# Softmax division on ScalarE, turned weights by a transposing DMA, and another order of the mixer slots

## The chip, the cores and the metric

The kernel runs on 8 NeuronCores of one Trainium2 chip. Each core takes one of the 8 prompts (2048 tokens) and 16 of the 128 sampled tokens; no data passes between the cores. The metric is the device time of the slowest core in microseconds.

## What is computed

One layer over tokens of width 1024, in three stages, each of which ends in a residual and a layer norm:

```python
h = LN1(alpha*h + 0.5*SwiGLU_1(h))                                  # D_FF = 2816
h = LN2(alpha*h + W_o[sig(ga)*(A(h) W_ao) + sig(gr)*(R(h) W_ro)])   # mixers
h = LN3(alpha*h + 0.5*SwiGLU_2(h))
```

A is attention over a sliding window of 128 tokens: 8 query heads, 2 key heads, a bias by distance, and one sink per head in the softmax. R is retention in chunks of 128 tokens with 4 heads of 128x128 state, rotary q and k, a norm per head and a swish gate. The part that the change is about:

```python
m = jnp.maximum(s.max(-1, keepdims=True), sink)
p = jnp.exp(s - m)
p = p / (p.sum(-1, keepdims=True) + jnp.exp(sink - m))
o = jnp.einsum('bnhgqs,bnshd->bnqhgd', p.astype(v.dtype), v)
```

## The kernel before

The order of every engine is written out by hand, one program for each (`pe_prog` for TensorE, `act_prog` for ScalarE, `dve_prog` for VectorE, `pool_prog` for GpSimd, `sp_prog` for the SyncE queue), and the engines wait for each other by semaphores. A name such as `pe_ro` is the part of PE's program for the step "ro".

**Feed-forward stages.** 110 units (`pe_unit`, L806) of 16 matmuls fill PSUM pairs, ScalarE takes the Silu (L1190), VectorE multiplies (L1402). Then `pe_down` (L832) makes 17 tiles of tokens, each followed by a layer norm on VectorE. At the start GpSimd issues the loads of the first weights (`pool_wup`, L591) and of the transposed input (`pool_x`, L600). Among the first units two small matmuls with seven small loads make the bias table (L1114, L1115, "the set").

**The mixer slots.** 16 slots s, one for each block of 128 prompt tokens, are software-pipelined. A step with s-1 or s-2 belongs to an earlier block. In a slot:

- *scores* (L888) fills PSUM banks 0 to 3 with this block's and the old block's scores. ScalarE copies one half to SBUF (`act_E`, L1216), VectorE lays the other half over it with a mask (`copy_predicated`, L1480), so that one 128x128 square per head holds the whole window. Only then does PE write *qk*, the projection of q and k (L958), over banks 0 and 1.
- VectorE adds the bias (L1484), takes the maximum (L1488), and two small steps (L1490, L1492) end in `d_max`. ScalarE runs eight exponentials, one per head, with their sums (L1228). VectorE makes the reciprocal (`dve_rec`, L1554 and L1556) and multiplies with it (`dve_P`, L1562) into `Pb`.
- PE turns `Pb` with eight transposes into PSUM (`pe_PT`, L929). VectorE multiplies the result by a triangle and by its complement (`dve_PT`, L1528 and L1529) into `PTm`, and PE multiplies by v (`pe_PV`, L938 and L940). ScalarE copies the output (`act_oa`, L1270).
- The rotary products on VectorE (L1520, L1521) are added by GpSimd (L684, L685) into `qk`. A transposing DMA from the SyncE queue makes `qkT` (L521). PE makes the retention scores *rs* (L908), VectorE masks them (L1500), PE adds inner and cross part, *ro* (L916, L918). VectorE takes statistics (L1534), `dve_gn` reduces them (L1540, L1543), GpSimd takes the power -0.5 (`pool_gn`, L702), `dve_gn2` ends it (L1549), ScalarE applies it (`act_on`, L1244), and GpSimd multiplies by the gate (`pool_r`, L710).
- The state goes PE *U* (L898), VectorE `dve_S` (L1510), GpSimd `Sg` (L697), ScalarE `Sb` (L1237). *vr*, *gr* and *v* are projections (L947, L965, L974), drained by ScalarE (L1257, L1252, L1266). `dve_sgr` (L1567) forms the gate.
- The columns of q and k for whole groups of tokens (*ct*, L866) are spread over the slots by `CT_SLOT`. The matmuls of the 16 old states (`pe_state`, L1016) are spread over slots 8 to 15, two in each. GpSimd issues a load of gate weights (`gw`, L664) at the start of slots 2 and 4, and six after slot 15.

**The gates.** After slot 15 come 40 gate units (L1032 to L1053), among them the last steps of blocks 14 and 15.

## Time and profile before

| | |
|---|---|
| median of 3 runs | 1467.63 us (1461.07 to 1468.4) |
| the profiled execution, its own time | 1458.77 us |
| its span, slowest core (core 7) | 1457.2 us |
| spans of the 8 cores | 1446.2 to 1457.2 us |
| PE busy | 1378.1 us (95%) |
| DVE busy | 682.1 us (47%) |
| ACT busy | 349.7 us (24%) |
| POOL busy | 285.6 us (20%) |

PE is TensorE, DVE VectorE, ACT ScalarE, POOL GpSimd, SP SyncE and SPq its DMA queue. A span goes from a core's first instruction to its last. Busy time of PE is modelled from pipelined matmuls, so a busy PE is not PE at its peak. In a row of the timeline stand the start and the duration in us, the engine, the line of the kernel, the operation with the tiles that it writes and reads, and the count; in brackets the idle time of the engine before it and what ended it.

### The profile page before, as it was taken

To read this page: it belongs to the slowest core of one execution; us is meant where nothing else is said; L and a number is where in the kernel's file an instruction comes from. 1 tells how busy PE (TensorE), PEld (TensorE's weight loads), DVE (VectorE), ACT (ScalarE), POOL (GpSimd) and SP (SyncE) were. 2 spreads that over 40 slices of the span, in tenths; PEclk is the share of its full clock that TensorE was granted. 3 is DMA by queue.
4 is the path that set the end of the run, shared out by engine and by line. 5 is a ranking of instruction groups with operands and counts; after the bars stand their busy time and mean duration, and the time that the engine had idled before them with its cause. 6 is when DMAs were issued, how large, how long until landed. Compare 5 with 4: busy or idle time off the path is not lost.

```text
span 1457.2 us, 22416 instructions; the slowest of 8 cores (1446.2 to 1457.2 us)
## 1 busy us (share of the span) xinstructions
PE 1378.1 (95%) x7991; PEld 731.3 (50%) x7991; DVE 682.1 (47%) x1161; ACT 349.7 (24%) x859; POOL 285.6 (20%) x312
## 2 busy tenths in 40 slices
PE   5999999999999987899799999989999999999996
PEld 2555555554444443465444445754655555544442
DVE  0222222225555586998853566856222222236554
ACT  1111111111111364666542222221211111100000
POOL 2010001001221133343343222410201112001111
PEclk9999999999999998999999999999999999999998
DMA  9494324403699334232259333562835556133331
GB/s 147 70 148 84 58 52 68 85 17 103 156 191 187 107 57 44 48 71 65 71 85 190 101 90 98 151 146 57 151 73 115 121 109 131 53 123 116 104 116 58
DMA packets 106013, 146.38 MB, mean 100 GB/s; under 512 B 65032, under 2 KB 68880, under 8 KB 105616
## 3 DMA queue, kind: packets, MB, share of 16 engines
q0 software_dynamic: 17024, 54.05, 22.9%
q1 hardware_dynamic: 88880, 90.90, 22.9%
q8 instruction: 66, 1.08, 0.3%
q14 instruction: 43, 0.35, 0.1%
HBM read 154.20 MB, written 32.09 MB: 128 GB/s over the span
## 4 chain that ended last, share of the span: by engine, by line
PE 88%; DVE 5%; DMA 3%; issue 2%; ACT 1%; POOL 0%; DVEq 0%; POOLq 0%; ACTq 0%; SPq 0%
PE ps L806 42%; PE ps L832 21%; PE ps L958 4%; PE ps L1032 3%; PE ps L1075 3%; PE ps L1037 3%; PE ps L1048 2%; PE ps L1053 2%; PE ps L947 1%; PE ps L965 1%; PE ps L866 1%; DMA hT<-hb 1%; DMA qkT<-qk 1%; DVE E L1480 1%; DMA hT<-xT 1%
## 5 line engine op out<-in xcount | busy, mean ns | idle before, releaser
L806 PE MATMUL ps<-hT,wup 128*128 128x512 bf16 (+2 forms) x3520 | 617.6, 338 | 18.9 <-DMA hT<-xT 16.3
L806 PEld LDWEIGHTS ps<-hT,wup 128*128 128x128 bf16 x3520 | 344.5, 98 | 290.9 <-issue 22.7
L1402 DVE TENSOR_TENSOR actT<-sg,ps 128x512 bf16<-128x512 f32 (+2 forms) x220 | 128.5, 584 | 466.5 <-ACT sg L1190 466.0
L832 PE MATMUL ps<-wdn,actT 128*128 128x512 bf16 x1408 | 304.7, 379 | 3.8 <-DVE actT L1402 2.5
L1190 ACT ACTIVATE sg<-ps 128x512 f32<-128x512 f32 (+2 forms) x220 | 113.4, 516 | 497.3 <-PE ps L806 497.3
L832 PEld LDWEIGHTS ps<-wdn,actT 128*128 128x128 bf16 x1408 | 137.4, 98 | 170.6 <-issue 5.6
L604 POOL TENSOR_TENSOR mvt<-mvt,cst 128x1 f32<-128x1 f32 x51 | 58.9, 1155 | 445.4 <-DVE mvt L1426 438.5
L1419 DVE SCALAR_TENSOR_TENSOR xr<-ps,xr 128x1024 f32<-128x1024 f32 x31 | 38.0, 1225 | 110.4 <-PE ps L832 110.4
L958 PE MATMUL ps<-w1b,hT 128*128 128x512 bf16 x256 | 61.2, 395 | 17.4 <-DVE E L1480 17.4
L722 POOL TENSOR_TENSOR mT<-ma,tb 128x512 bf16<-128x512 f32 (+2 forms) x40 | 52.2, 1307 | 110.8 <-DVE tb L1579 96.5
L1032 PE MATMUL ps<-hT,gw 128*128 128x512 bf16 (+2 forms) x320 | 63.3, 341 | 5.1 <-ACT ta L1277 4.6
L1037 PE MATMUL ps<-hT,gw 128*128 128x512 bf16 (+2 forms) x320 | 63.1, 341 | 0.0
L1075 PE MATMUL ps<-wo,mT 128*128 128x512 bf16 x256 | 57.9, 379 | 0.0
L1228 ACT ACTIVATE E<-E,sm 128x128 f32<-128x128 f32 x128 | 49.9, 392 | 29.0 <-DVE sm L1492 29.0
L591 POOL DMA_DIRECT2D wup<-f1u x22 | 12.0, 555 | 221.1 <-PE ps L806 220.3
L649 POOL TENSOR_TENSOR stS<-stS,cst 128x512 f32<-128x512 f32 x16 | 16.6, 1037 | 181.6 <-DMA stS<-st 168.5
L958 PEld LDWEIGHTS ps<-w1b,hT 128*128 128x128 bf16 x256 | 24.8, 101 | 53.1 <-issue 28.3
L1575 DVE SCALAR_TENSOR_TENSOR ma<-ta,ps 128x512 f32<-128x512 f32 (+2 forms) x40 | 23.3, 582 | 58.4 <-PE ps L1048 37.7
L1198 ACT CAST hb<-xr 128x1024 bf16<-128x1024 f32 (+1 forms) x17 | 17.8, 1047 | 136.4 <-DVE xr L1437 73.6
L1437 DVE SCALAR_TENSOR_TENSOR xr<-xr,mvt,lnb 128x1024 f32<-128x1024 f32 (+1 forms) x33 | 42.4, 1284 | 17.1 <-POOL mvt L604 17.1
L1032 PEld LDWEIGHTS ps<-hT,gw 128*128 128x128 bf16 x320 | 31.3, 99 | 30.7 <-issue 6.1
L1037 PEld LDWEIGHTS ps<-hT,gw 128*128 128x128 bf16 x320 | 31.7, 99 | 25.0
(184 smaller groups left out, 1267.8 us busy)
## 6 DMA issues: line engine op xcount, KB each, us to landing
wup<-f1u POOLq DMA_DIRECT2D x22, 512.0 KB, 7.3
wup<-f2u POOLq DMA_DIRECT2D x22, 512.0 KB, 6.0
xr<-xp SPq DMA_DIRECT2D x16, 512.0 KB, 4.9
res<-xr SPq DMA_DIRECT2D x16, 512.0 KB, 7.5
xm<-res SPq DMA_DIRECT2D x16, 512.0 KB, 4.1
res<-xm SPq DMA_DIRECT2D x16, 512.0 KB, 2.7
xr<-res SPq DMA_DIRECT2D x16, 512.0 KB, 3.7
yp<-xr SPq DMA_DIRECT2D x15, 512.0 KB, 2.6
```

Of the source, the lines that this page charges most:

```text
L604: e.tensor_tensor(out=mvt[:, 3:4], in0=mvt[:, 2:3], in1=cst[:, C_MH:C_MH + 1], op=ALU.pow).then_inc(sem("g_rstd"), 1)
L722: e.tensor_tensor(out=mT[g][:, dt, 0:n], in0=ma[v % 2][:, 0:n], in1=tb[v % 2][:, 0:n], op=ALU.add).then_inc(sem("g_m"), 1)
L806: ins = e.matmul(ps[:, b + half, 0:n], lhsT=wup[(j + 2) % 6][:, kc, half, :], rhs=hT[g][:, kc, :], start=(kc == 0), stop=(kc == 7))
L832: ins = e.matmul(ps[0:n, 2 * (i % 3) + dh, :], lhsT=actT[g][:, j, lc:lc + n], rhs=wdn[:, j, dh * 512:(dh + 1) * 512], start=(j == 0), stop ...
L958: ins = e.matmul(ps[:, b, :], lhsT=hT[g][:, kc, lc:lc + 128], rhs=w1b[:, kc, 128 + b * 512:640 + b * 512], start=(kc == 0), stop=(kc == 7))
L1032: ins = e.matmul(ps[:, 0, 0:n], lhsT=gw[dt][:, kc, :], rhs=hT[g][:, kc, :], start=(kc == 0), stop=(kc == 7))
L1037: ins = e.matmul(ps[:, 1, 0:n], lhsT=gw[dt][:, 8 + kc, :], rhs=hT[g][:, kc, :], start=(kc == 0), stop=(kc == 7))
L1075: ins = e.matmul(ps[0:n, 4 + dh, :], lhsT=mT[g][:, kc, lc:lc + n], rhs=wo[:, kc, dh * 512:(dh + 1) * 512], start=(kc == 0), stop=(kc == 7))
L1190: e.activation(out=sg[u % 3][:, 0:n], in_=ps[:, 2 * pair_of(f, u), 0:n], func=AF.Silu).then_inc(sem("a_silu"), 1)
L1228: e.activation(out=E[s % 2][:, h, :], in_=E[s % 2][:, h, :], func=AF.Exp, bias=sm[:, s % 2, 1, h:h + 1], accum_out=sm[:, s % 2, 2, h:h + 1])
L1402: e.tensor_tensor(out=actT[g][:, j, :], in0=sg[u % 3][:, 0:n], in1=ps[:, 2 * pair_of(f, u) + 1, 0:n], op=ALU.mult).then_inc(sem("d_act"), 1)
L1437: e.scalar_tensor_tensor(out=h, in0=h, scalar=mvt[0:n, 3:4], in1=lnw[1][0:n], op0=ALU.mult, op1=ALU.add).then_inc(sem("d_h"), 1)
```

## The change

It moves the division to ScalarE (`act_P`, eight `activation` with the reciprocal as scale), makes the turned weights by a DMA transpose into a new SBUF tile `PT`, masks them from there, and reorders the steps of a slot on all engines. It also moves the set from unit 7 to unit 15, makes GpSimd wait for the first weight load before it issues the next ones, delays `pool_r` until `d_max` of the current slot, moves three groups of *ct*, and merges two semaphores of the last tile. The core of the diff:

```diff
-for _g, _slots in ((1, (0, 0, 1, 2, 3)), (2, (4, 4, 5, 6, 7)), (3, (8, 8, 8, 9, 9)), (4, (9, 10, 10, 11, 11))):
+for _g, _slots in ((1, (0, 0, 1, 2, 3)), (2, (4, 4, 5, 5, 6)), (3, (7, 7, 8, 8, 9)), (4, (9, 10, 10, 11, 11))):
...
+        PT = Z.alloc("PT", [128, 8, 128], BF16)
...
+        def sp_PT(e, k):
+            e.wait_ge(sem("a_P"), k + 1)
+            if k:
+                e.wait_ge(sem("d_PT"), k)
+            e.dma_start_transpose(out=PT[:], in_=Pb[:].rearrange("p a b -> p (a b)")).then_inc(sem("t_PT"), 16)
...
                 if s >= 1:
                     sp_qkT(e, s - 1)
+                    sp_PT(e, s - 1)
...
             pool_x(e, 0)
+            e.wait_ge(sem("ld_up0"), 16)
             for j in (1, 2, 3):
...
         def pool_r(e, k):
             e.wait_ge(sem("a_on"), k + 1)
-            e.wait_ge(sem("d_sgr"), k + 1)
+            e.wait_ge(sem("d_max"), min(k + 3, 16))
...
-        def pe_PT(e, k):
...
-            for i in range(8):
-                ins = e.transpose(out=psT16[5][:, i * 128:(i + 1) * 128], in_=Pb[:, i, :], identity=identb[:])
-            ins.then_inc(sem("p_PT"), 1)
...
-            for u in range(7):
+            for u in range(15):
                 pe_unit(e, 0, u)
...
                 pe_scores(e, s)
-                if s >= 2:
-                    pe_ro(e, s - 2)
                 if s == SMP_SLOT + 2:
                     pe_sampled_qkT(e)
+                if s > ST_SLOT:
+                    pe_state(e, 2 * (s - ST_SLOT) - 1, s)
+                if s >= 2:
+                    pe_PV(e, s - 2)
                 for _ in CT_SLOT[s]:
                     pe_ct(e, nct)
                     nct += 1
-                if s >= 2:
-                    pe_PV(e, s - 2)
                 pe_proj_qk(e, s)
+                pe_proj_gr(e, s)
                 if s >= 1:
+                    pe_U(e, s - 1)
                     pe_rs(e, s - 1)
                 pe_proj_vr(e, s)
                 if s >= ST_SLOT:
-                    pe_state(e, 2 * (s - ST_SLOT))
-                pe_proj_gr(e, s)
+                    pe_state(e, 2 * (s - ST_SLOT), s)
                 if s >= 1:
-                    pe_U(e, s - 1)
-                    pe_PT(e, s - 1)
-                if s >= ST_SLOT:
-                    pe_state(e, 2 * (s - ST_SLOT) + 1)
+                    pe_ro(e, s - 1)
                 pe_proj_v(e, s)
...
             for h in range(8):
-                if h == 4:
-                    act_vr(e, s)
-                    if s >= 2:
-                        act_Sb(e, s - 1)
-                    act_tg(e, s)
                 e.activation(out=E[s % 2][:, h, :], in_=E[s % 2][:, h, :], func=AF.Exp, bias=sm[:, s % 2, 1, h:h + 1],
...
+        def act_P(e, s):
+            e.wait_ge(sem("d_rec"), s + 1)
+            if s:
+                e.wait_ge(sem("t_PT"), 16 * s)
+            for h in range(8):
+                ins = e.activation(out=Pb[:, h, :], in_=E[s % 2][:, h, :], func=AF.Copy, scale=sm[:, s % 2, 0, h:h + 1])
+            ins.then_inc(sem("a_P"), 1)
...
+                if s >= 1:
+                    act_P(e, s - 1)
                 for _ in CT_SLOT[s]:
                     act_ct(e, nct)
                     nct += 1
                 if s >= 2:
                     act_oa(e, s - 2)
+                    act_Sb(e, s - 1)
                     act_on(e, s - 2)
                 act_exp(e, s)
+                act_tg(e, s)
+                act_vr(e, s)
                 act_v(e, s)
...
             e.copy_predicated(out=x[:], mask=m, data=old).then_inc(sem("d_E"), 1)
             if s >= 2:
-                dve_gn2(e, s - 2)
+                dve_gn(e, s - 2, own)
             e.wait_ge(sem("d_E"), s + 1)
             own.done(e.tensor_tensor(out=x[:], in0=x[:], in1=Bcomb[:], op=ALU.add))
+            if s >= 2:
+                dve_gn2(e, s - 2)
             own.wait()
...
-            e.tensor_tensor(out=PTm[:, 0, :, :], in0=pt, in1=trib[:, 0, :].unsqueeze(1).to_broadcast([128, 8, 128]), op=ALU.mult)
+            e.tensor_tensor(out=PTm[:, 0, :, :], in0=PT[:], in1=trib[:, 0, :].unsqueeze(1).to_broadcast([128, 8, 128]), op=ALU.mult)
...
-        def dve_P(e, s):
...
             for s in range(16):
-                if s >= 2:
-                    dve_stats(e, s - 2, own)
-                if s >= 1:
-                    dve_rec(e, s - 1, own)
-                if s >= 2:
-                    dve_gn(e, s - 2, own)
                 dve_E(e, s, own)
-                if s >= 1:
-                    dve_P(e, s - 1)
                 dve_rot(e, s)
                 if s >= 1:
                     dve_scm(e, s - 1)
                     dve_S(e, s - 1)
                 dve_sgr(e, s)
+                dve_rec(e, s, own)
                 if s >= 1:
                     dve_PT(e, s - 1)
+                    dve_stats(e, s - 1, own)
```

## Rows read from the trace of the kernel before

**Rows 1.** Busy time by stage (count), last three: granted PE clock, DMA share, GB/s.

```profile
501.20:742.75 241.55, 206.61 (x1476) 115.55 (x1476) 200.50 (x379) 147.18 (x494) 89.07 (x79) 0.96 0.28 55
```

**Rows 2.** The longest of PE's waits in the slots: us in total, times, longest.

```profile
PE ps L958 <- DVE E L1480: 17.4, 11, 2.8
```

**Rows 3.** Timeline of slot 7, from its scores to those of slot 8.

```profile
607.24 0.61 PE L888 MATMUL ps<-kaT,qaT 64*128 64x256 bf16 x8 [0.78 <-DVE sgr L1567]
...
610.26 1.29 DVE L1480 COPY_PREDICATED E<-pmask,ps 128x1024 f32<-128x1024 int32 x1
...
611.70 1.23 DVE L1484 TENSOR_TENSOR E<-E,Bcomb 128x1024 f32<-128x1024 f32 x1
...
611.81 3.61 PE L958 MATMUL ps<-w1b,hT 128*128 128x512 bf16 x16 [1.12 <-DVE E L1480]
...
615.08 0.17 DVE L1492 TENSOR_TENSOR sm<-sinkb,sm 128x8 f32<-128x8 f32 x1
...
616.40 1.22 DVE L1520 TENSOR_TENSOR rA<-ps,rot 128x1024 f32<-128x1024 f32 x1
...
617.47 1.15 ACT L1257 ACTIVATE vrb<-ps,cst 128x128 bf16<-128x128 f32 x4 [0.41 <-PE ps L947]
...
621.00 0.61 PE L888 MATMUL ps<-kaT,qaT 64*128 64x256 bf16 x8 [0.78 <-DVE sgr L1567]
```

**Rows 4.** Timeline of slot 4: its scores, qkT, the gw load, rs, scores of slot 5.

```profile
554.75 0.61 PE L888 MATMUL ps<-kaT,qaT 64*128 64x256 bf16 x8 [0.78 <-DVE sgr L1567]
...
556.00 1.22 SPq L521 DMA_TRANSPOSE qkT<-qk  x1
...
556.15 0.64 POOL L664 DMA_DIRECT2D gw<-wg  x1
...
571.07 0.58 PE L908 MATMUL ps<-qkT 128*128 128x128 bf16 x4 [7.59 <-DMA qkT<-qk]
...
579.69 0.61 PE L888 MATMUL ps<-kaT,qaT 64*128 64x256 bf16 x8 [0.78 <-DVE sgr L1567]
```

**Rows 5.** Timeline of PE: scores of slots 12 and 13, qk of slot 13.

```profile
679.36 0.61 PE L888 MATMUL ps<-kaT,qaT 64*128 64x256 bf16 x8
...
693.92 0.61 PE L888 MATMUL ps<-kaT,qaT 64*128 64x256 bf16 x8
...
698.80 5.30 PE L958 MATMUL ps<-w1b,hT 128*128 128x512 bf16 x16 [2.76 <-DVE E L1480]
```

**Rows 6.** Busy time of two us of slot 13; the columns are those of rows 1.

```profile
700.00:702.00 2.00, 2.00 (x6) 0.67 (x5) 1.84 (x2) 0.42 (x2) 1.26 (x1) 0.50 0.00 0
```

**Rows 7.** Three lines over all slots: ns min/median/max, then first and last start.

```profile
L1490 DVE TENSOR_TENSOR sm<-sm,nsink x16: 168/626/1202, 506.9 to 732.2; 128x8 f32<-128x8 f32 x16
...
L702 POOL TENSOR_TENSOR gmv<-gmv,cst x16: 1019/1020/1969, 529.2 to 767.8; 128x4 f32<-128x4 f32 x16
...
L1529 DVE TENSOR_TENSOR PTm<-ps,trib x16: 680/682/689, 526.6 to 761.4; 128x1024 bf16<-128x1024 bf16 x16
```

**Rows 8.** Timeline of VectorE after slot 15.

```profile
744.45 1.23 DVE L1562 TENSOR_TENSOR Pb<-E,sm 128x1024 bf16<-128x1024 f32 x1
...
746.66 0.17 DVE L1549 SCALAR_TENSOR_TENSOR gmv<-gmv 128x4 f32<-128x4 f32 x1 [0.98 <-POOL gmv L702]
```

**Rows 9.** Timeline of GpSimd at the end of slot 7.

```profile
620.24 1.27 POOL L685 TENSOR_TENSOR qk<-rA,rB 128x512 bf16<-128x512 f32 x1
621.47 1.04 POOL L697 TENSOR_TENSOR Sg<-Sst,cst 128x512 f32<-128x512 f32 x1
```

**Rows 10.** The exponentials in the page's groups: busy us, mean ns, idle before.

```profile
L1228 ACT ACTIVATE E<-E,sm 128x128 f32<-128x128 f32 x128 | 49.9, 392 | 29.0 <-DVE sm L1492 29.0
```

**Rows 11.** Landing times of all 16 issues of L521.

```profile
DMA to landing us min/median/max: 3.1/3.1/14.8
```

**Rows 12.** Timeline of the start: PE at the first unit of group 1.

```profile
34.23 10.52 PE L806 MATMUL ps<-hT,wup 128*128 128x512 bf16 x48 [1.86 <-DVE actT L1402]
```

**Rows 13.** Landing of group 1's input, issued (L600) at 4.9 and 5.4 us.

```profile
DMA to landing us min/median/max: 25.9/27.2/28.5
```

More of the change, by code:

```diff
@@ L415, in sp_prog @@
             for i in range(4):
-                e.wait_ge(sem("st_h%d" % i), 16 * (x_total(3, i) - (1 if i == (NT - 1) % ring(2) else 0)))
-            e.wait_ge(sem("st_last"), 32)
+                e.wait_ge(sem("st_h%d" % i), 16 * (x_total(3, i) + (1 if i == (NT - 1) % ring(2) else 0)))
             for name in ("st_kws", "st_vws", "st_kn", "st_vn", "st_kwp", "st_vwp", "st_sp"):
@@ L556, in sp_mixer @@
             sp_qkT(e, 15)
+            sp_PT(e, 15)
             sp_rT(e, 14)
@@ L715, in pool_m @@
             if v == 2:
-                e.wait_ge(sem("d_P"), 16)
+                e.wait_ge(sem("a_P"), 16)
             if g in (2, 3) and dt == 0:
@@ L862, in pe_ct @@
                     e.wait_ge(sem("a_v"), s)
-                if bank == 5 and s >= 2:
-                    e.wait_ge(sem("d_PT"), s - 1)
+                if bank == 5 and s > SMP_SLOT + 2:
+                    e.wait_ge(sem("a_sqT"), 1)
             for kc in range(8):
@@ L1005, in pe_sampled_qkT, with pe_state @@
             ins.then_inc(sem("p_sqT"), 1)
-        def pe_state(e, b):
+        def pe_state(e, b, s):
             e.wait_ge(sem("ld_st%d" % (b % 2)), 16 * (b // 2 + 1))
@@ L1013, in pe_state @@
                 e.wait_ge(sem("a_ct"), ct_until(ST_SLOT - 1))
+            e.wait_ge(sem("a_v"), s)
+            e.wait_ge(sem("a_ct"), ct_until(s if b % 2 == 0 else s - 1))
             for h in range(4):
@@ L1116, in pe_prog @@
             e.wait_ge(sem("set_done"), 1)
-            for u in range(7, NU):
+            for u in range(15, NU):
                 pe_unit(e, 0, u)
@@ L1142, in pe_prog @@
                 if s >= ST_SLOT:
-                    pe_state(e, 2 * (s - ST_SLOT))
-                pe_proj_gr(e, s)
+                    pe_state(e, 2 * (s - ST_SLOT), s)
                 if s >= 1:
-                    pe_U(e, s - 1)
-                    pe_PT(e, s - 1)
-                if s >= ST_SLOT:
-                    pe_state(e, 2 * (s - ST_SLOT) + 1)
+                    pe_ro(e, s - 1)
                 pe_proj_v(e, s)
-            pe_ro(e, 14)
+            pe_state(e, NS - 1, 16)
             for what, i in order_gates():
@@ L1283, in act_prog @@
         def act_prog(e):
-            for u in range(7):
+            for u in range(15):
                 act_unit(e, 0, u)
@@ L1290, in act_prog @@
             e.copy(out=biasx[:], in_=ps[:, 7, 0:128]).then_inc(sem("set_done"), 1)
-            for u in range(7, NU):
+            for u in range(15, NU):
                 act_unit(e, 0, u)
@@ L1325, in act_prog @@
                     e.copy(out=ksb[:], in_=kaT[:, SEQ:SEQ + NS]).then_inc(sem("a_qs"), 1)
-                if s == 15:
-                    e.wait_ge(sem("p_so"), NS)
-                    e.copy(out=oTs[:], in_=ps[:, 4, 384:512]).then_inc(sem("a_oTs"), 1)
+            act_P(e, 15)
+            e.wait_ge(sem("p_so"), NS)
+            e.copy(out=oTs[:], in_=ps[:, 4, 384:512]).then_inc(sem("a_oTs"), 1)
             late = None
@@ L1523, in dve_PT @@
         def dve_PT(e, k):
-            e.wait_ge(sem("p_PT"), k + 1)
+            e.wait_ge(sem("t_PT"), 16 * (k + 1))
             if k:
                 e.wait_ge(sem("p_PV"), k)
-            pt = psT16[5].rearrange("p (h q) -> p h q", q=128)
-            e.tensor_tensor(out=PTm[:, 0, :, :], in0=pt, in1=trib[:, 0, :].unsqueeze(1).to_broadcast([128, 8, 128]), op=ALU.mult)
-            e.tensor_tensor(out=PTm[:, 1, :, :], in0=pt, in1=trib[:, 1, :].unsqueeze(1).to_broadcast([128, 8, 128]), op=ALU.mult).then_inc(sem("d_PT"), 1)
+            e.tensor_tensor(out=PTm[:, 0, :, :], in0=PT[:], in1=trib[:, 0, :].unsqueeze(1).to_broadcast([128, 8, 128]), op=ALU.mult)
+            e.tensor_tensor(out=PTm[:, 1, :, :], in0=PT[:], in1=trib[:, 1, :].unsqueeze(1).to_broadcast([128, 8, 128]), op=ALU.mult).then_inc(sem("d_PT"), 1)
         def dve_stats(e, k, own):
@@ L1556, in dve_rec @@
             e.reciprocal(out=q[:, 0, :], in_=q[:, 0, :]).then_inc(sem("d_rec"), 1)
-        def dve_P(e, s):
-            e.wait_ge(sem("d_rec"), s + 1)
-            if s:
-                e.wait_ge(sem("p_PT"), s)
-            e.tensor_tensor(out=Pb[:], in0=E[s % 2][:], in1=sm[:, s % 2, 0, :].unsqueeze(2).to_broadcast([128, 8, 128]), op=ALU.mult
-                            ).then_inc(sem("d_P"), 1)
         def dve_sgr(e, s):
@@ L1659, in dve_prog @@
             own = Own(e)
-            for u in range(4):
+            for u in range(12):
                 dve_unit(e, 0, u)
@@ L1668, in dve_prog @@
             e.tensor_tensor(out=pmask[:], in0=cset[:, S_TRI:S_TRI + 128], in1=ident, op=ALU.subtract).then_inc(sem("d_set"), 1)
-            for u in range(4, NU):
+            for u in range(12, NU):
                 dve_unit(e, 0, u)
@@ L1692, in dve_prog @@
                     dve_sampled_dot(e, own)
-            dve_stats(e, 14, own)
-            dve_rec(e, 15, own)
             dve_gn(e, 14, own)
-            dve_P(e, 15)
             dve_gn2(e, 14)
```

22 lines of the change are left out of this document (7 added, 15 removed).

## The prediction

> **What bounds the kernel now.** I read the stages first. The feed-forward stages keep PE busy almost without a gap. The mixer slots do not: in 241.55 us PE works 206.6, VectorE 200.5, ScalarE 147.2 [rows 1]. The longest of PE's waits there is VectorE's: 17.4 us for the predicated copy before qk [rows 2]. The timeline shows why. From scores to scores slot 7 takes 13.76 us [rows 3], and along VectorE's queue I find only about 0.5 us without work in it. VectorE's queue sets the slot; ScalarE and PE have gaps.
>
> Two dearer spots stand out. In slot 4 the transposing DMA of qkT was issued 0.15 us before a load of gate weights, and rs waited 7.59 us for it; that slot took 24.9 us [rows 4]. In slot 13 PE stood 2.76 us and then ran qk in 5.30 us where slot 7 needed 3.61 [rows 3, 5], at a granted clock of 0.50, the lower of its two levels [rows 6].
>
> So I judge the change by one question: how long is a slot on VectorE's queue afterwards, and does another chain become longer? I count from c, the start of the predicated copy (L1480).
>
> **What VectorE loses.** `dve_P` goes. Between L1492 at 615.08 and L1520 at 616.40 [rows 3] nothing else ran, and without it L1520 could follow after 0.18: 1.14 us less. L1490, a step on 128x8, has a median of 0.63 us against 0.17 at best [rows 7]; it is long where `pool_r` runs beside it. With `pool_r` held until `d_max`, 0.46 us go.
>
> **What VectorE gains in waits.** After slot 15 `dve_gn` was followed directly by a VectorE pass with both inputs in SBUF (L1562), and POOL's power of -0.5 (L702) took the 1.97 us of rows 7 where its median is 1.02; `dve_gn2` waited 0.98 us for it [rows 8]. The new `dve_E` makes this pattern in each slot from 2 on: the bias add, also with two SBUF inputs, follows `dve_gn` directly, with `dve_gn2` behind it. So +0.98 us, less 0.24 of handover gaps that the old order had around `dve_gn2`: +0.74. The bounds are 0, if POOL gets in first, and 1.2, the whole pass.
>
> The chain to `d_max`: copy 1.3, `dve_gn`'s small steps 0.5 (moved here, no new work), bias add at c+1.8. From there to L1492 it was 615.08 - 611.70 = 3.38 us [rows 3]; less 0.46 and plus 0.74, c+5.7, and its end c+5.85. The two rotary passes, 1.13 apart, end at c+8.1 (qk, started at c+1.6 and 3.61 long, is in time). Retention mask and state follow, 0.6 each, to c+9.3.
>
> ScalarE now runs all 8 exponentials, 0.39 each [rows 10], and the sink's before tanh: from c+6.0 to c+9.2. Tanh of 128x512 I estimate at 0.6, half of the four quarter passes that took 1.15 [rows 3], so c+9.8. `dve_sgr` waits for it: +0.63. The old waits and gaps before `dve_S` and before the statistics go, since U and ro come earlier in PE's order: -0.61.
>
> `dve_rec` adds two SBUF columns at c+10.5. POOL's two rotary sums, 1.27 each, run from c+8.4 to c+10.9, and `Sg`, 1.04, after them [rows 9]. By the behaviour of L1490 the add waits until 10.9: +0.4. The masks L1528 and L1529 looked free. They take 0.68 each today with one input from PSUM [rows 7], 0.6 apart, and I keep that (bounds: 0.5, and 1.2, the f32 pass of L1484). But now both inputs are in SBUF and `Sg` has just begun, so the first one waits: +0.6. Statistics, 0.8, end the slot.
>
> Sum: 13.76 - 1.14 - 0.46 + 0.74 + 0.63 - 0.61 + 0.4 + 0.6 = **13.9 us a slot**, with 12.3 (no collision at all) and 15.0 (masks at 1.2 each) as ends. An ordinary slot gains nothing.
>
> The Trainium skill, page "SBUF — State Buffer", section "Who interferes with whom", says that a VectorE instruction with two SBUF inputs and a GpSimd one that reads SBUF exclude each other, and that the first to issue keeps the other out for its whole length. By that rule all three collisions happen, as in the sum. Rows 7 and 8 agree with it for VectorE behind POOL and for POOL behind VectorE.
>
> **The other queues.** ScalarE's new work is eight 128x128 passes. Four with a scale take 1.15 us [rows 3], so about 2.2 us; at the exponential's 0.39 it would be 3.1. They run from c-1.0, behind `act_E`, to c+1.2. The ct step waits for PE until c+2.2; ct, oa and Sb, 0.6 each, end by c+4.0. The step on waits for `dve_gn2` until c+4.3 anyway and is done at c+5.8, just before `d_max`. So the division is covered with about 1 us to spare; beyond that each 0.1 us counts. ScalarE's share becomes (147 + 35)/226, 81%. Scores of the next slot need vr drained: c+9.8 + 1.15 + 0.2 = c+11.1. Scores, `act_E` and handovers add 1.9: the next copy could start at c+13.0, under 13.9.
>
> PE loses eight small transposes a slot behind VectorE's pace: no gain. But PV now stands before the ct steps and needs the masks, which end 0.8 us before the next c. So PV runs from c-0.5 to c+0.2. One ct of 512 columns is half of L958's 3.61: qk then starts at c+2.0, harmless. With two (slots 4 and 5 in the new table) qk ends at c+7.3 and the rotary pass waits 1.5 us: +3.0 us in all. The pairs of slots 7 to 11 are narrow and fit.
>
> The SyncE queue gets `sp_PT` before the rot load and rT. Pb is ready at c+1.2 and needed turned at c+11.3. A transpose of the same size lands 3.1 us after issue at the median [rows 11]: 7 us of slack. In slots 8 to 14 the load of the odd old state waits for `pe_state`, moved into the next slot. qkT is queued behind it, issued about c+13; it lands by the next c+2.5 and is needed at +7.3. `pool_r` ends at c+7.3, before the rotary sums at 8.4.
>
> **Where the gain is.** qkT(3) no longer waits for ro(2) in slot 4. It is issued at the end of slot 3, one `Sg` ahead of the gate weights, and has 10 us until rs. So slot 4's 24.9 us become 13.9 + 1.5. PT(1) and PT(3) are issued amid those loads; I allow 1 us together. Slots 8 to 15 took 14.6 us (679.36 to 693.92) [rows 5] or more, because U stood behind state steps and VectorE waited for it; it no longer does. PV cuts the idle stretches, so the runs at half clock should go.
>
> Sum: 1.6 to the first copy, 13 for slot 0, 14 distances of 13.9 = 194.6, +0.5 for the sampled step, +3.0, +1, and 12.3 from c of slot 15 to the first gate: 226. Against 241.6: **-16 us**.
>
> **The rest.** The start: PE's 1.86 us before group 1 is named a wait for VectorE [rows 12], but the input was issued at 5.4 and landed 28.5 us later [rows 13], at 33.9, just before 34.2. That is a DMA, and moving the set does not touch it. The set costs PE the same at unit 15. Holding back the next weights leaves the same bytes ahead of group 1: 0, with +1.5 (an empty queue) and -1.9 (that whole wait) as ends. The merged semaphores change nothing.
>
> The profiled execution took 1458.77 us (span 1457.2), 0.6% under the median 1467.63. -16 makes it 1443; I forecast the median, 1451. A measurement of this kernel can tell about 0.5% (7 us) from no change.
>
> **The rivals.**
> *The collisions hardly occur.* If POOL gets in between and the masks miss `Sg`, the slot is bound by the chain over the exponentials, 12.4 us: 14 x 1.5 = 21 us more, 1430. For it: the margins are tenths of a us. Against: rows 8, the same order of steps. Chance 0.22.
> *The masks from SBUF are slow.* At 1.2 us each a slot takes 15.0: 14 x 1.1 = 15 us given back, 1466. For it: both inputs in SBUF is new. Against: they are bf16, at 0.68 today. Chance 0.15.
> *The turned weights come late (slower).* `sp_PT` is issued at c+1.3; beyond 10 us of landing VectorE waits at L1528, and each us counts in 15 slots. From 11.1 us on the gain is gone. At 12 us it is -16 + 30 = +14, 1482; rows 11 show 14.8 once. For it: two transposes a slot now share the queue with state loads. Against: the median of 3.1. Chance 0.11.
> The Trainium skill, page "VectorE: DVE Perf Modes", section "The three transpose paths", gives 1309 ns for one 128x128 transpose by DMA and 390 by TensorE, and prefers TensorE where PSUM will do. Eight by that figure are an estimate of 10.5 us, just over the 10 us at which VectorE begins to wait; rows 11 show 3.1 for the same eight squares.
>
> **How the numbers follow.** The forecast has 0.52; its own range, from the ends of the start and a few tenths a slot, is 1440 to 1461. The range 1431 to 1465 reaches to the first rival and nearly to the second. Faster: the forecast but for its upper edge, and the first rival, 0.71. Same: the second rival and that edge, 0.17. Slower: the third and a little for a later cover lost on ScalarE, 0.12.
>
> **What would show it.** Right: slots near 13.9 us apart, L702 near 1.97 in the slots, L1549 after a wait of 1 us, the first mask or L1554 stretched beside POOL, no wait of rs in slot 4, qk at 3.61 throughout. Wrong: slots at 12.4, masks over 1 us, or L1528 waiting for PT in more than slots 2 and 4.

## The result, and the profile after

The changed kernel took 1458.4 us (median) where the kernel before took 1465.3 us in the runs beside it: **ratio 0.9965, 95% interval 0.9951 to 0.9979**, some 5 us faster. The forecast was 16 us faster. The sign held and the size did not.

The stage that the change touches runs from the first scores to the first gate matmul. On the slowest core of each profile it went from 241.5 us (core 7) to 236.0 (core 6); as a mean of the eight cores, from 239.2 to 236.9. The forecast had 226. The two slowest cores flatter the change: core 7 had the longest stage of the eight before, core 6 the shortest after. The mean span of a core fell by 4.1 us, 2.3 of them in this stage and 1.7 in the gate stage behind it, which the forecast did not price. The stage of the changed kernel in one row (columns as in [rows 1]):

```profile
500.76:736.75 235.99, 204.75 (x1357) 112.17 (x1357) 191.74 (x365) 179.20 (x618) 102.72 (x79) 0.94 0.39 73
```

VectorE lost work (191.7 us against 200.5 in [rows 1]) and ScalarE gained 32. The clock granted to TensorE is the first thing out of place: 0.94 as a mean. PE's waits in this stage (us in total, times, longest):

```profile
PE ps L938 <- DVE PTm L1538: 15.0, 13, 2.0
PE ps L899 <- ACT vrb L1260: 6.2, 8, 1.2
PE ps L958 <- DVE E L1488: 5.9, 5, 1.3
PE ps L1003 <- POOL qk L701: 2.1, 1, 2.1
```

The wait for the predicated copy, 17.4 us in [rows 2], is down to 5.9. A new one has taken its place: PV (L938), for the masked weights, 1.8 to 2.0 us in nearly every slot from 2 on. Slot 7, the slot shown in [rows 3], from each engine's timeline:

```profile
602.79 1.07 DVE L1563 TENSOR_TENSOR sm<-sm 128x8 f32<-128x8 f32 x1
...
603.80 1.04 POOL L707 TENSOR_TENSOR Sg<-Sst,cst 128x512 f32<-128x512 f32 x1
...
603.94 0.61 PE L899 MATMUL ps<-kaT,qaT 64*128 64x256 bf16 x8 [0.59 <-ACT vrb L1260]
...
604.14 1.25 DVE L1537 TENSOR_TENSOR PTm<-PT,trib 128x1024 bf16<-128x1024 bf16 x1
605.31 0.68 DVE L1538 TENSOR_TENSOR PTm<-PT,trib 128x1024 bf16<-128x1024 bf16 x1
...
606.35 0.41 PE L938 MATMUL ps<-PTm,vtok 128*64 128x512 bf16 x2 [1.80 <-DVE PTm L1538]
...
606.72 1.29 DVE L1488 COPY_PREDICATED E<-pmask,ps 128x1024 f32<-128x1024 int32 x1
...
608.67 3.62 PE L958 MATMUL ps<-w1b,hT 128*128 128x512 bf16 x16
...
608.68 1.90 POOL L712 TENSOR_TENSOR gmv<-gmv,cst 128x4 f32<-128x4 f32 x1 [3.84 <-DVE gmv L1552]
...
610.68 0.17 DVE L1558 SCALAR_TENSOR_TENSOR gmv<-gmv 128x4 f32<-128x4 f32 x1 [0.98 <-POOL gmv L712]
...
612.38 0.17 DVE L1502 TENSOR_TENSOR sm<-sinkb,sm 128x8 f32<-128x8 f32 x1
...
616.57 0.69 DVE L1569 SCALAR_TENSOR_TENSOR sgr<-sgr,ps 128x512 f32<-128x512 f32 x1 [0.39 <-ACT sgr L1255]
...
617.17 0.61 DVE L1563 TENSOR_TENSOR sm<-sm 128x8 f32<-128x8 f32 x1
...
617.73 0.61 PE L899 MATMUL ps<-kaT,qaT 64*128 64x256 bf16 x8 [0.65 <-ACT vrb L1260]
```

Three things are to be seen. The slot is 617.73 - 603.94 = 13.79 us long. The small steps meet GpSimd where the sum put them: the reciprocal's add (L1563) takes 0.61 us at the end of this slot (617.17; the 1.07 at 602.79 ends slot 6, where the clock had fallen), the first mask (L1537) 1.25 beside Sg, GpSimd's power (L712) 1.90 beside the bias add, with VectorE waiting 0.98 for it. And PE stands 1.80 us ahead of PV with all its other work of the slot queued behind.

Slot 7 is one of the good ones. The slots of the two kernels, scores to scores, on the cores of the two profiles (7 and 6; of slot 15 the time to the gate), with the granted clock of each slot after:

```
slot     0    1    2    3    4    5    6    7    8    9   10   11   12   13   14   15
before 12.5 12.5 14.4 14.1 24.9 13.8 13.8 13.8 14.6 14.6 14.6 14.6 14.6 16.6 14.6 17.7
after  12.5 12.4 15.9 14.4 15.6 17.2 15.3 13.8 15.7 13.8 14.0 13.9 15.0 16.1 14.9 15.6
clock  1.00 1.00 0.89 1.00 1.00 0.90 0.89 1.00 0.89 1.00 1.00 1.00 0.89 0.79 0.89 1.00
```

Slot 4 gave 9.4 us and slots 9 to 11 some 0.7 each. Slots 2, 5, 6 and 8 took 7.5 us back, and all of them have a clock under 1.00; on this core the clock fell before only in 4, 13 and 15. Not every gap brings a fall: PE stood as long ahead of PV in slots 3, 4 and 7 (1.80 to 1.91 us), and there the clock stayed at 1.00. What decides between them no run shows. Slot 13 shows what such a fall does. First PE's and VectorE's lines, then two windows inside qk:

```profile
692.38 0.41 PE L938 MATMUL ps<-PTm,vtok 128*64 128x512 bf16 x2 [0.56 <-DVE PTm L1538]
...
694.24 6.42 PE L958 MATMUL ps<-w1b,hT 128*128 128x512 bf16 x16 [1.23 <-DVE E L1488]
...
700.84 1.23 DVE L1530 TENSOR_TENSOR rA<-ps,rot 128x1024 f32<-128x1024 f32 x1 [2.31 <-PE ps L958]
```

```profile
694.00:696.00 2.00, 1.76 (x5) 0.68 (x6) 1.57 (x6) 1.18 (x3) 1.34 (x1) 0.50 0.82 175
696.00:698.00 2.00, 2.00 (x6) 0.63 (x5) 1.32 (x2) 1.02 (x3) 0.56 (x1) 0.50 0.66 130
```

PE had run eight state steps of one column each (L1018, 1.02 us), and then waited 0.56 us ahead of PV and 1.23 us ahead of qk. Then the clock was 0.50 (1.2 GHz), qk took 6.42 us instead of 3.62, and VectorE's rotary pass stood 2.31 us for it. In this way a gap of PE reaches VectorE's queue.

### The profile page after: what moved, and what is told of

Its sections match the earlier page's. It is cut to its first block, busy times and chain, and to the rows that moved or that the text cites. A ratio compares the mean times of both kernels' runs of the same rounds, so it can differ in the third digit from the quotient of the medians.

```text
span 1453.3 us, 22316 instructions; the slowest of 8 cores (1443.9 to 1453.3 us)
## 1 busy us (share of the span) xinstructions
PE 1376.6 (95%) x7863; PEld 728.0 (50%) x7863; DVE 673.3 (46%) x1145; ACT 382.7 (26%) x987; POOL 297.7 (20%) x312
## 4 chain that ended last, share of the span: by engine, by line
PE 82%; DVE 6%; issue 4%; DMA 3%; ACT 3%; POOL 1%; DVEq 0%; POOLq 0%; ACTq 0%; SPq 0%
PE ps L817 41%; PE ps L843 21%; PE ps L1034 3%; PE ps L1039 3%; PE ps L1077 3%; PE ps L958 2%; PE ps L877 2%; PE ps L1050 2%; PE ps L1055 2%; DMA hT<-xT 2%; ACT E L1222 2%; DMA hT<-hb 1%; POOL gmv L712 1%; DVE sm L1563 1%; DVE sm L1498 1%
## 5 line engine op out<-in xcount | busy, mean ns | idle before, releaser
L817 PE MATMUL ps<-hT,wup 128*128 128x512 bf16 (+2 forms) x3520 | 617.8, 339 | 18.2 <-DMA hT<-xT 17.4
L958 PE MATMUL ps<-w1b,hT 128*128 128x512 bf16 x256 | 64.8, 411 | 6.0 <-DVE E L1488 5.9
```

What stands on the lines that cost most here:

```text
L817: ins = e.matmul(ps[:, b + half, 0:n], lhsT=wup[(j + 2) % 6][:, kc, half, :], rhs=hT[g][:, kc, :], start=(kc == 0), stop=(kc == 7))
L958: ins = e.matmul(ps[:, b, :], lhsT=hT[g][:, kc, lc:lc + 128], rhs=w1b[:, kc, 128 + b * 512:640 + b * 512], start=(kc == 0), stop=(kc == 7))
```

## The experiments

Two theories stood at the start. **A:** the missing gain went to PE, which idles ahead of PV, and to the clock that falls after it. **B:** VectorE's queue with its collisions holds the slots, and the clock only follows. "Stage" below is the mean of the eight cores from the first scores to the first gate. It is the cleaner measure, because the slowest core's time also holds a stall behind the stage (at the end of this text). Each ratio is to the kernel before in the runs beside it.

```
                                     us     ratio to before, 95%     stage
before                             1465.3   1                        239.2
after                              1458.4   0.9965 [0.9951, 0.9979]  236.9
PV behind ct                       1449.4   0.9902 [0.9886, 0.9918]  229.8
filling ahead of PV                1453.4   0.9928 [0.9912, 0.9944]  234.0
norm's last step later             1458.8   0.9959 [0.9944, 0.9975]  233.9
PV behind ct and that step         1450.2   0.9898 [0.9880, 0.9916]  226.2
before, gate weights moved         1455.8   0.9956 [0.9930, 0.9983]  232.3
weights turned by TensorE          1446.9   0.9883 [0.9867, 0.9899]  222.9
division back on VectorE           1476.6   1.0086 [1.0068, 1.0104]  252.2
both edits, idle stretches filled  1434.4   0.9797 [0.9777, 0.9817]  218.5
Sg moved                           1456.8   0.9942 [0.9926, 0.9957]  231.2
filled, and Sg moved               1430.6   0.9768 [0.9754, 0.9782]  218.0
filled, weights turned by TensorE  1432.3   0.9780 [0.9766, 0.9793]  218.5
```

### PV behind the ct steps

```diff
-                if s >= 2:
-                    pe_PV(e, s - 2)
                 for _ in CT_SLOT[s]:
                     pe_ct(e, nct)
                     nct += 1
+                if s >= 2:
+                    pe_PV(e, s - 2)
```

> The changed kernel (1458.4 us, 0.9965 of the kernel before), with one thing undone: in each slot PV(s-2) stands behind the slot's ct steps again, as in the kernel before, so that TensorE has the ct matmuls while VectorE masks the turned weights. Theory A (the missing gain is TensorE's: it idles about 1.8 us ahead of PV in almost every slot, and its granted clock then falls to half in slots 2, 5, 6 and 8): the clock is 1.00 in these four slots, slots 4 and 5 also lose their late rotary, and slots 2, 4, 5, 6 and 8 (15.9, 15.6, 17.2, 15.3 and 15.7 us) come to about 14 each: 7 to 9 us less than the changed kernel, about 1450, ratio about 0.990. Slots 12 to 14 have no ct and stay at 15 to 16 us. Rival B (VectorE's queue with its three port collisions holds those slots, and the clock only follows): within 2 us of the changed kernel, 1456 to 1460. Rival C (PV behind ct makes ACT's eviction of PV, and with it the cast of the state, late): 1460 or more.

Measured: 1449.4 us, 0.9902, 9 us less than the changed kernel. Slots 4, 5, 6 and 8 are at 13.8, 14.0, 14.5 and 13.9. Slot 5 in the profile of this kernel, PE's timeline:

```profile
572.34 0.61 PE L899 MATMUL ps<-kaT,qaT 64*128 64x256 bf16 x8 [0.74 <-ACT vrb L1260]
572.89 3.63 PE L877 MATMUL ps<-hT,w1a 128*128 128x512 bf16 x16
576.44 0.41 PE L938 MATMUL ps<-PTm,vtok 128*64 128x512 bf16 x2
...
577.00 3.63 PE L958 MATMUL ps<-w1b,hT 128*128 128x512 bf16 x16
```

The changed kernel's ct in the same slot:

```profile
574.84 4.71 PE L877 MATMUL ps<-hT,w1a 128*128 128x512 bf16 x16
```

No gap before PV, ct at 3.63 us instead of 4.71, and qk starts 4.7 us after the scores instead of 8.0. Slots 2, 3 and 12 to 15 were not cured: 2 still waits 2.1 us for the sampled heads, 3 has a single ct, and the others have none to put in the gap. On three cores slots 2 and 3 took 17.0 and 15.6 us, at a clock of 0.80 and 0.89. This run shows that the place of PV cost 9 us of the time, 7.1 by the stage. It does not yet separate the late rotary from the clock.

### The idle stretch ahead of PV filled

```diff
+        def pe_fill(e, s, n):
+            ...
+            for i in range(n):
+                e.matmul(ps[:, 5 if s >= 12 else 6, :], lhsT=w1b[:, i, 0:128], rhs=w1b[:, i, 128:640], start=True, stop=True)
...
                 if s >= 2:
+                    pe_fill(e, s, 8)
                     pe_PV(e, s - 2)
+                    if s >= 12:
+                        pe_fill(e, s, 5)
```

> The changed kernel with matmuls added whose result nobody reads: 8 of 512 columns (about 1.8 us at the full clock) between the scores and PV from slot 2 on, and 5 more behind PV in slots 12 to 15. They fill the time in which TensorE waits for the masks. Theory A (the clock falls after the idle stretch ahead of PV, and that costs about 10 us of the stage): granted clock 1.00 in nearly all slots, the slots with a fall (2, 5, 6, 8, 12, 13, 14) come to within 0.5 us of their neighbours without one (13.8 to 14.0), the time is 1447 to 1452, ratio about 0.989 to 0.992, though more work is done. Rival B (the falls cost nothing, or have another cause): 1458 to 1462, as the added 1.8 us lie in time that was idle or push PV back a little. Rival C (slots 4 and 5 owe their length to PV standing ahead of three or more microseconds of ct, not to the clock): those two stay at 15.5 and above while the others fall.

Measured: 1453.4 us, 0.9928: 5 us less, with 132 matmuls more, and just short of the 1447 to 1452 expected of theory A. Slot 5 again, now with the filling (L940) and the clock of the whole slot:

```profile
572.46 1.90 PE L940 MATMUL ps<-w1b 128*128 128x512 bf16 x8
574.33 0.41 PE L948 MATMUL ps<-PTm,vtok 128*64 128x512 bf16 x2
...
574.89 3.63 PE L877 MATMUL ps<-hT,w1a 128*128 128x512 bf16 x16
```

```profile
571.92:587.64 15.72, 14.85 (x93) 7.22 (x93) 12.31 (x26) 11.88 (x40) 6.30 (x5) 1.00 0.26 50
```

PV starts when it did before (2.4 us behind the scores), yet on this core (core 3) the clock is 1.00 in all sixteen slots. Slots 5, 6, 8, 12, 13 and 14 took 15.7, 14.0, 14.0, 14.2, 14.3 and 14.2 against 17.2, 15.3, 15.7, 15.0, 16.1 and 14.9: **7.7 us, the price of the clock.** Slots 4 and 5 stayed at 15.5 and 15.7 (the expectation's rival C), so the 1.7 and 1.9 us that they are above slot 7's 13.8 are the late rotary and not the clock. In slots 9 to 11, where state steps already stood in the gap, eight matmuls were too many: 15.0 instead of 13.9, 3.3 us given away. And slot 2 was not cured everywhere. Its 2.1 us wait for the sampled heads stands ahead of the filling, and on six of the eight cores the clock fell there to 0.90 or lower and the slot took 17.2 to 18.8 us, against 15.8 to 17.0 in the changed kernel. Theory B had no change in the slots with a fall, and is out.

### The norm's last step behind the reduction

```diff
             own.done(e.tensor_tensor(out=x[:], in0=x[:], in1=Bcomb[:], op=ALU.add))
-            if s >= 2:
-                dve_gn2(e, s - 2)
             own.wait()
...
             own.done(e.tensor_reduce(out=q[:, 0, :], in_=x[:], axis=AX.X, op=ALU.max, negate=True))
+            if s >= 2:
+                dve_gn2(e, s - 2)
```

> The changed kernel with one wait moved: VectorE's last step of the norm, which waits for GpSimd's power, stands behind the row-maximum reduction and no longer ahead of it. VectorE's 0.98 us wait in each slot goes, as the power then runs beside the reduction. Theory A' (VectorE's queue alone sets the slot): 0.9 us less in each of 14 slots, about 12 us, 1446, ratio about 0.987. Rival B' (the slot is set by two queues at once: ScalarE's chain of normalization, exponentials, tanh and the eviction of vr, and TensorE's chain from PV through ct, qk, gr, rs and vr, which ends only 0.2 us before ScalarE needs it at 616.2): 0.1 to 0.3 us per ordinary slot, 1 to 4 us in all, 1454 to 1458, and VectorE shows a new wait for scores' eviction or for TensorE instead of the one removed.

Measured: 1458.8 us, 0.9959; the time is no different from the changed kernel's, and slot 7 is at 13.7. The stage is 3.0 us shorter all the same (233.9), about half of it because slot 8 is at 13.9 on seven cores and has no fall there. VectorE's waits in the stage, on the slowest core of each profile, first of the changed kernel, then of this one:

```profile
DVE rA L1530 <- PE ps L958: 16.7, 10, 3.5
DVE gmv L1558 <- POOL gmv L712: 13.8, 14, 1.0
```

```profile
DVE rA L1530 <- PE ps L958: 28.3, 16, 4.6
...
DVE gmv L1558 <- POOL gmv L712: 1.3, 1, 1.3
```

The totals are of two cores with falls in different slots. Slot 7 has none on either, and shows the exchange:

```profile
614.87 1.23 DVE L1530 TENSOR_TENSOR rA<-ps,rot 128x1024 f32<-128x1024 f32 x1 [0.89 <-PE ps L958]
```

In this slot the 0.98 us wait for the power is gone, and VectorE stands 0.89 us for qk instead. So VectorE's queue is not the only bound of an ordinary slot. The chain from the masks over PV, ct and qk to the rotary pass is as long to a tenth of a us.

### Both edits together

> Both edits at once: PV behind the ct steps, and the norm's last step behind the reduction. By theory B' of the run with the norm's step alone, TensorE's chain is shortened by the first and ScalarE's by the second, so the two together give more than their sum: slots 2 to 11 come to 12.9 to 13.3 us (from 13.8 and up), 14 to 17 us less than the changed kernel, 1441 to 1444, ratio about 0.984. If the two are independent, the gains add: about 9 plus 2, 1447. If VectorE's remaining instructions hold the slot after both, ordinary slots with ct stay at 13.5 or more and the time is 1449 or above.

The two diffs above in one kernel. Measured: 1450.2 us, 0.9898; stage 226.2, against 229.8 and 233.9 for each alone. Slots 7 to 11 are at 13.3 on six of the eight cores, so the second edit, worth 0.1 us to such a slot by itself, is worth 0.6 once PE's chain is shorter. The time shows none of it (1450.2 against 1449.4, where 1441 to 1444 were expected): the falls in slots 2, 3 and 12 to 15 differ by core, and the slowest core had the stall behind the stage as well.

### The stall of slot 4 alone, in the kernel before

```diff
-                if s in (2, 4):
-                    pool_gw(e, s // 2 - 1)
                 if s >= 2:
                     pool_gn(e, s - 2)
+                if s in (2, 4):
+                    pool_gw(e, s // 2 - 1)
```

> The kernel BEFORE with one thing moved: in slots 2 and 4 GpSimd issues the load of gate weights behind its power for the norm, some 3 us after qkT's transposing DMA was issued, where it was issued 0.15 us after it. If the stall of slot 4 (15 of 24.9 us late qkT, 20 to 25 us by core) is the collision of these two transfers, slot 4 comes to 14.0 to 15.5 on every core, the stage to about 231 to 233 and the time to 1456 to 1459, ratio 0.994 to 0.996: as much as the whole change brought. If qkT(3) is late for another reason (the transposes of before waiting for ro(2)), slot 4 stays above 20 and the ratio is 1.000.

Measured: 1455.8 us, 0.9956 [0.9930, 0.9983]. Slot 4 is at 14.3 on every core, where it was 20.0 to 24.9. SyncE's and GpSimd's lines of slot 4:

```profile
555.05 1.22 SPq L521 DMA_TRANSPOSE qkT<-qk  x1
...
557.03 1.02 POOL L702 TENSOR_TENSOR gmv<-gmv,cst 128x4 f32<-128x4 f32 x1 [1.76 <-DVE gmv L1543]
558.02 0.64 POOL L664 DMA_DIRECT2D gw<-wg  x1
```

Three us between the two issues, instead of the 0.15 of [rows 4], and rs no longer waits. **This one line gives as much as the whole change.** By the stage, the stall was worth 6.9 us; the rest of the change cost 236.9 - 232.3 = 4.6.

### The weights turned by TensorE again

```diff
+            for i in range(8):
+                ins = e.transpose(out=psT16[5][:, i * 128:(i + 1) * 128], in_=Pb[:, i, :], identity=identb[:])
+            ins.then_inc(sem("p_PT"), 1)
...
                     pe_rs(e, s - 1)
+                    pe_PT(e, s - 1)
...
-            e.tensor_tensor(out=PTm[:, 0, :, :], in0=PT[:], in1=trib[:, 0, :].unsqueeze(1).to_broadcast([128, 8, 128]), op=ALU.mult)
+            e.tensor_tensor(out=PTm[:, 0, :, :], in0=pt, in1=trib[:, 0, :].unsqueeze(1).to_broadcast([128, 8, 128]), op=ALU.mult)
```

> The changed kernel with the turn of the weights undone: TensorE transposes them again (eight small transposes behind rs), and the masks read PSUM; order, division on ScalarE and the rest stay. If the first mask's 1.25 us (0.68 in the kernel before) is the port shared with GpSimd's Sg, both masks take 0.68 here, the masks end about 0.6 us sooner, TensorE's idle time ahead of PV is about 1.2 instead of 1.8 us, and some of the falls of the clock go: 3 to 7 us less than the changed kernel, 1451 to 1455, ratio 0.991 to 0.994. If TensorE's chain holds the slot, its eight transposes (about 0.5 us) give this back: 1457 to 1460. If the DMA turn was worth something in itself (a third less PSUM traffic, free queue): above 1461.

Measured: 1446.9 us, 0.9883: 11.5 us less than the changed kernel, more than expected. The first mask in all 16 slots, with the weights in SBUF (changed kernel) and in PSUM (this one):

```profile
L1537 DVE TENSOR_TENSOR PTm<-PT,trib x16: 684/1250/1476, 525.7 to 754.3; 128x1024 bf16<-128x1024 bf16 x16
```

```profile
L1552 DVE TENSOR_TENSOR PTm<-ps,trib x16: 673/692/693, 528.3 to 746.5; 128x1024 bf16<-128x1024 bf16 x16
```

With one input in PSUM the mask never meets GpSimd. PE's wait ahead of PV fell from 15.0 us to 5.1 in five places:

```profile
PE ps L949 <- DVE PTm L1553: 5.1, 5, 1.4
```

So of the two halves of the change the other order with ScalarE's division is worth 16 us of the stage (239.2 to 222.9, 7 of them the stall of slot 4), and the DMA turn gives 14 back. Slots 4 and 5 stay at 15.4 and 15.2, with PV still ahead of two ct steps. Two things changed at once here, the mask's input and eight transposes more on PE. The run with the state's decay moved, below, tries the first by itself.

### The division back on VectorE

```diff
+        def dve_P(e, s):
+            ...
+            e.tensor_tensor(out=Pb[:], in0=E[s % 2][:], in1=sm[:, s % 2, 0, :].unsqueeze(2).to_broadcast([128, 8, 128]), op=ALU.mult
+                            ).then_inc(sem("a_P"), 1)
...
                     dve_stats(e, s - 1, own)
+                dve_P(e, s)
```

> The changed kernel with the division undone: VectorE divides again (one pass of 128x1024, 1.2 us) at the end of its slot, ScalarE does not (2.44 us less per slot). If VectorE's queue sets the slot, ordinary slots go from 13.8 to about 14.9 and the time rises by 12 to 16 us, to about 1472, ratio 1.004 to 1.007. If ScalarE's chain (norm, exponentials, tanh, vr) sets it together with TensorE's, the slot changes by under 0.4 us and the time by under 5. The masks stand ahead of the division, so TensorE's wait ahead of PV is no longer than in the changed kernel either way; 1458 plus or minus 5 then.

Measured: 1476.6 us, 1.0086: 18 us more, where 12 to 16 were expected; the stage is 15.2 us longer. Slot 7 is at 14.9, 1.1 over the changed kernel, as the forecast's 1.14 for this step has it. Slots 12 to 14 are at 17, and the slowest core's mean clock is 0.974 where it was 0.985. Adding a us to VectorE's queue lengthens the slot by a us, while taking one away shortens it by a tenth (the step of the norm, above): two chains of equal length.

### The decay of the state moved

```diff
                     pool_gn(e, s - 2)
+                    pool_Sg(e, s - 2)
...
-                if s >= 1:
-                    pool_Sg(e, s - 1)
```

> The changed kernel with one GpSimd step moved: the decay of the state (Sg, 1.04 us, two inputs in SBUF), which runs beside the first mask, stands behind the norm's power of the next slot, beside the row-maximum reduction (one input). The turn by DMA and the order of TensorE stay. Undoing the turn by DMA gave 12 us. If what the DMA turn costs is this collision (mask 1.25 instead of 0.68, in the queue ahead of PV and of the next copy), the first mask takes 0.68 here, ordinary slots come to 13.2 to 13.5, TensorE idles 1.2 us ahead of PV, and most of the 12 us come back: 1447 to 1452, ratio 0.989 to 0.992. If the gain of undoing the turn came from TensorE's eight transposes filling its queue and holding its clock, or from the transposing DMA being gone, this run stays within 3 us of the changed kernel, 1456 to 1459, though the mask is shorter.

Measured: 1456.8 us, 0.9942; stage 231.2. By the time this is the second expectation (1456 to 1459); by the stage it gives 5.7 of the 14 us that the TensorE turn gave. The expectation missed something. GpSimd's and VectorE's lines:

```profile
596.07 1.03 POOL L707 TENSOR_TENSOR Sg<-Sst,cst 128x512 f32<-128x512 f32 x1
```

```profile
596.20 0.93 DVE L1558 SCALAR_TENSOR_TENSOR gmv<-gmv 128x4 f32<-128x4 f32 x1 [0.98 <-POOL gmv L712]
...
604.30 0.69 DVE L1537 TENSOR_TENSOR PTm<-PT,trib 128x1024 bf16<-128x1024 bf16 x1
```

The mask is free (0.69 instead of 1.25), but the norm's last step, 128x4, now starts 0.13 us behind Sg and takes 0.93 instead of 0.17. VectorE's queue gained nothing: ordinary slots went from 13.8 to 14.1. All the same the stage is 5.7 us shorter. The masks end earlier against the scores, slots 4 and 6 are 0.5 to 1.4 us shorter on most cores, and PE's wait ahead of PV is 9.9 us in place of 15.0:

```profile
PE ps L938 <- DVE PTm L1538: 9.9, 11, 1.4
```

Some 1.7 us of it have nothing to do with the masks. In slot 2 the sampled heads' sums on GpSimd no longer stand behind Sg, PE waits 0.7 us for them instead of 2.1, and the slot is at 14.1 to 14.8 instead of 15.8 to 17.0. A longer ordinary slot and a shorter stage fit theory A and not B; how much of it is the clock this run does not say, as its slowest core still has a fall in six slots. As the collision only moved, the run does not show either how much of the 14 us was the collision and how much the eight transposes gave by keeping PE busy.

### Three kernels with the idle stretches filled

The first has both edits and the filling only where PE still stood (nine matmuls ahead of the sampled transposes, seven in slot 3, seven and four around PV in slots 12 to 15).

> PV behind the ct steps, the norm's last step behind the reduction, and matmuls whose result nobody reads only where TensorE still idled with these two edits: nine ahead of the sampled transposes of slot 2, seven ahead of slot 3's single ct, and in slots 12 to 15 (no ct) seven ahead of PV and four behind it. If the falls of the clock come from these idle stretches, it is 1.00 in every slot of every core: slots 2 and 3 14.3 each on all cores (14.3 to 17.0 and 14.3 to 15.6 without the filling), slots 12 to 14 14.0 each, slot 15 16.5, stage 220 to 222 on every core (223.4 to 227.8 without), 1444 to 1447, ratio 0.987 to 0.989. If the filling only takes up time, 1450 or more.

Measured: 1434.4 us, 0.9797, 10 us under the 1444 to 1447 expected. Slots 2 to 14 agree to 0.1 us on all cores, which they do in none of the kernels without filling: 14.4, 14.3, 13.7, 14.0, 14.1, then 13.3 to 13.6. The stage of its slowest core, and PE's waits there:

```profile
503.37:721.86 218.49, 204.88 (x1416) 113.84 (x1417) 185.36 (x368) 176.16 (x618) 102.38 (x79) 1.00 0.40 79
```

```profile
PE ps L899 <- ACT vrb L1277: 7.4, 10, 1.2
PE ps L968 <- DVE E L1505: 4.4, 5, 1.3
```

Against the same kernel without filling the stage is 7.7 us shorter, and the clock 1.00 throughout it. The time is 15.8 us shorter. The other 8 us lie outside it, mostly behind: from the first gate to the next up projection the slowest core needed 223.5 us here and 235.6 there, where it had the stall told at the end. Why these three kernels do not show the stall was not tried, so these 8 us are not the price of the clock in the slots.

> The run with PV behind ct, the norm's last step behind the reduction and the idle stretches filled (1434.35 us, 0.9797, slots of 13.3), with the decay of the state moved as well, so that the first mask no longer meets it. If VectorE's queue holds the slots of 13.3, they come to 12.7 to 12.9, the stage from 218.5 to 211 to 213 and the time to 1427 to 1430, ratio 0.975 to 0.977. If ScalarE's or TensorE's chain holds them by now, the gain is under 2 us: 1432 to 1435.

With Sg moved as well (filling of 9, 6, 6 and 4 matmuls): 1430.6 us, 0.9768, the fastest kernel of the study and just between its two expectations. The stage is only 0.5 us shorter, which slot 2 alone gives (13.9 instead of 14.4), and slots 7 to 11 stay at 13.3 to 13.7; the intervals of the two ratios overlap. A part of what VectorE no longer loses to the mask it loses to ScalarE's tanh. The first line is of the kernel above, the others are of this one:

```profile
DVE sgr L1586 <- ACT sgr L1272: 10.6, 14, 1.5
```

```profile
DVE sgr L1586 <- ACT sgr L1272: 14.1, 15, 1.5
DVE rA L1547 <- PE ps L968: 10.5, 13, 1.4
```

> The same edits (PV behind ct, the norm's last step behind the reduction, idle stretches filled) with the weights turned by TensorE and masked from PSUM, as in the run that undid the DMA turn. No collision of the masks; but half of the ct steps use the bank of the turned weights and wait for the masks, so slots whose first ct is of that bank keep some idle time. If the collision alone made the DMA turn dear, this is about as fast as the run above with the state's decay moved, 1427 to 1432, ratio 0.975 to 0.978. If the bank binds, slots 4 to 11 are at 13.5 or more and the time is 1434 to 1440.

With the weights turned by TensorE instead of Sg moved (8, 5, 5 and 4 matmuls): 1432.3 us, 0.9780, stage 218.5. Slot 6 is at 12.9 (14.1 in the first of the three), but slots 9 to 11 are at 13.7 (13.3). So the sums are equal (218.5 both ways) while the slots are not. With PE's gaps closed the two ways of turning come out alike, and this suggests that most of the 14 us went through PE's idle time and clock. It does not prove it, since the expectation's wait of the ct steps for the masks may hide a gain in slots 9 to 11.

## Why the prediction was partly right

**The stall of slot 4: right.** Forecast 13.9 + 1.5 = 15.4, measured 15.6, and rs waits for nothing. Undone alone it is worth 6.9 us as a mean of the cores. The forecast took core 7's 24.9, the worst of eight (20.0 to 24.9).

**The ordinary slot: right in its sum.** Forecast 13.9, measured 13.8. The wait for the power is 0.98 (+0.98 forecast before the handover gaps), the wait for tanh 0.39 (+0.63), the first mask +0.57 (+0.6), the reciprocal's add 0.61, 0.44 over its shortest of 0.16 (+0.4). In the slots made long by a fall or a late rotary, where VectorE does not wait for tanh, the add took up to 1.09. One figure on the way does not follow from its terms: 1.8 + 3.38 - 0.46 + 0.74 is 5.5 and not 5.7. With the whole 0.98 it is 5.7, and L1502 started 5.66 us behind the copy (612.38 - 606.72). The Trainium skill, page "SBUF — State Buffer", section "Who interferes with whom", lets a VectorE instruction with two SBUF inputs and a GpSimd one that reads SBUF exclude each other. The rows agree for the power, the add and the first mask, and for the 128x4 step in the run with Sg moved.

**Slots 9 to 11: right**, 14.6 to 13.9.

**The step that failed: "PV cuts the idle stretches, so the runs at half clock should go."** Its own times had this gap: the next scores end at c+11.7 (c+11.1 and 0.6), the masks let PV start at c+13.4, so PE stands 1.7 us. Measured were 1.80. The prediction charged it as a late rotary in slots 4 and 5 (+3.0; the filling shows +3.6), called it harmless elsewhere, and put the clock at nothing. But PV stands at the head of PE's slot and cuts nothing: what was PE's gap ahead of qk became its gap ahead of PV, and on the slowest core the clock fell in seven slots where it had in three. The filled kernel prices the falls in six of them at 7.7 us. Slots 2, 5, 6, 8 and 12 to 14 together are 12.8 us above 13.9 each, and the forecast had allowed 2.5 of them (sampled step, one load, slot 5's rotary): this is the 10 us between 226 and 236. The errors in the other slots cancel by luck: slot 1 was 1.5 us shorter than forecast, slots 0, 3 and 15 together some 1.7 longer.

**"VectorE's queue sets the slot": half of it.** True for added work (division back: +1.1). Not for removed work (a tenth), since PE's chain from the masks to qk is as long.

**ScalarE's division: right.** Eight passes took 2.44 us (2.2 forecast) and delayed no slot of the changed kernel.

**The turned weights: in time, and yet dear.** The DMA landed 3.5 us after issue at the median and 7.4 at worst, and no mask waited for it. So the rival "come late" did not happen. The estimate from the figure of the Trainium skill, page "VectorE: DVE Perf Modes", section "The three transpose paths", was 10.5 us for eight squares; here the measurement decides, at a third of it. The same page's section "Rules for kernel authors" has TensorE for a 128x128 transpose where PSUM will do, and the run with TensorE agrees (-11.5 us). The transfer was not the reason, as no mask waited for it. The collision of the mask is a part of it; how large a part stays open. The rival "masks from SBUF are slow" had the right instruction: the first mask was at 1.25. It was the collision that the forecast had already counted, and the second mask stayed at 0.68.

**The start: 0, right.** The down projection begins at 330.4 us as a mean of the cores before and at 330.3 after.

## What to carry to other kernels

When a step is moved to the head of an engine's queue, ask what it waits for there: everything behind it inherits the wait. In this kernel the price was not only TensorE's gap but in seven of sixteen slots the clock of what followed, so put independent matmuls in the gap, and try useless ones where there are none, no more than the gap holds. Before crediting a large rewrite with a gain, undo the one stall that it happens to remove: here one moved DMA issue gave all of it. And where a removed wait brings next to nothing, look for the second chain of the same length; it takes both cuts to see either.
